# The branch stage of a two-block forward pass, its small units and dense tiles in another order

**Trace summary.** One profiled execution on the slowest core, in us unless ns is written; L12 is line 12 of the kernel. 1 busy time (PEld: TensorE's weight loads), 2 busy tenths in 40 slices (PEclk: granted clock), 3 DMA queues, 4 the chain that ended last, 5 costly groups with the idle time before them and its releaser, 6 DMA issues.

```text
span 1878.2 us, 23836 instructions
## 1 busy us (share of the span) xinstructions
PE 1845.1 (98%) x8578; PEld 1494.6 (80%) x8578; DVE 788.6 (42%) x1295; ACT 706.0 (38%) x948; POOL 907.9 (48%) x710
## 2 busy tenths in 40 slices
PE   8999999999999889999999999999999999999998
PEld 6888888886878657888888888887877888888887
DVE  4222236226666554234222212256656465545312
ACT  6443423222323552234443422245334444444222
POOL 5444445386657424354444454353433454454542
PEclk9999999999999999999999999999999999999999
DMA  5333233253223212233223233232221223223331
GB/s 185 99 101 101 87 100 102 70 147 101 73 90 96 85 45 79 73 119 99 92 93 102 93 93 93 80 120 80 68 79 68 90 90 101 96 94 98 93 94 52
DMA packets 53556, 174.58 MB, mean 93 GB/s; under 512 B 6368, under 2 KB 8672, under 8 KB 53488
## 3 DMA queue, kind: packets, MB, share of 16 engines
q1 hardware_dynamic: 53312, 173.37, 29.0%
q10 hardware_dynamic: 176, 0.30, 0.1%
HBM read 166.56 MB, written 2.10 MB: 90 GB/s over the span
## 4 chain that ended last, share of the span: by engine, by line
PE 96%; DVE 2%; ACT 1%; DMA 0%; issue 0%; SPq 0%; POOL 0%; POOLq 0%; DVEq 0%; ACTq 0%
PE acc L1586 28%; PE acc L1588 28%; PE acc L1587 28%; PE acc L1689 1%; PE acc L1691 1%; PE acc L1690 1%; PE aux L1839 1%; PE aux L1868 1%; PE acc L1990 0%; PE acc L1985 0%; PE acc L1889 0%; PE aux L1828 0%; PE aux L1976 0%; DVE probs L1310 0%; DVE bias L1255 0%; ACT w_hi L654 0%
## 5 line engine op out<-in xcount | busy, mean ns | idle before, releaser
L572 POOL TENSOR_TENSOR w_lo<-w_raw,w_hi 128x512 fp32r<-128x512 f32 x634 | 821.7, 1319 | 934.2 <-ACT w_hi L654 934.2
L1586 PE MATMUL acc<-u_hi,w_lo 128*128 128x512 f32 x1560 | 618.4, 396 | 0.0
L1587 PE MATMUL acc<-u_lo,w_hi 128*128 128x512 f32 x1560 | 608.5, 390 | 0.0
L1588 PE MATMUL acc<-u_hi,w_hi 128*128 128x512 f32 x1560 | 608.4, 390 | 0.0
L654 ACT ACTIVATE w_hi<-w_raw 128x1024 fp32r<-128x1024 f32 (+1 forms) x317 | 326.0, 1033 | 550.3 <-PE acc L1588 474.1
L1586 PEld LDWEIGHTS acc<-u_hi,w_lo 128*128 128x128 f32 x1560 | 293.5, 188 | 71.9 <-issue 9.6
L1588 PEld LDWEIGHTS acc<-u_hi,w_hi 128*128 128x128 f32 x1560 | 293.5, 188 | 62.5
L1587 PEld LDWEIGHTS acc<-u_lo,w_hi 128*128 128x128 f32 x1560 | 293.7, 188 | 61.8 <-issue 2.4
L1586 PE MATMUL acc<-hid_hi,w_lo 128*128 128x512 f32 (+1 forms) x550 | 212.0, 386 | 0.0
L1588 PE MATMUL acc<-hid_hi,w_hi 128*128 128x512 f32 (+1 forms) x550 | 210.6, 383 | 0.0
L1587 PE MATMUL acc<-hid_lo,w_hi 128*128 128x512 f32 (+1 forms) x550 | 208.7, 379 | 0.0
(11 more groups left out here) (328 smaller groups left out, 2074.3 us busy)
## 6 DMA issues: line engine op xcount, KB each, us to landing
w_raw<-in_w_up SPq DMA_DIRECT2D x132, 512.0 KB, 3.5
w_raw<-in_w_mix SPq DMA_DIRECT2D x67, 512.0 KB, 3.9
w_raw<-in_w_down SPq DMA_DIRECT2D x48, 512.0 KB, 3.5
w_raw<-in_w_gla SPq DMA_DIRECT2D x30, 512.0 KB, 3.2
w_raw<-in_w_down SPq DMA_DIRECT2D x24, 384.0 KB, 3.1
w_raw<-in_w_ple SPq DMA_DIRECT2D x10, 512.0 KB, 3.6
tmp<-tmp SPq DMA_DIRECT2D x36, 64.0 KB, 2.0
h<-in_xT SPq DMA_DIRECT2D x8, 256.0 KB, 5.3
```

The costliest lines, as they stand in the source:

```text
L572: ins = pool.tensor_tensor(w_lo[:, slot, part], w_raw[:, slot, part], w_hi[:, slot, part].bitcast(F32), ALU.subtract)
L1586: pe.matmul(o, w_lo[:, slot, columns], x_hi, start=first, stop=False)
L1587: pe.matmul(o, w_hi[:, slot, columns], x_lo, start=False, stop=False)
L1588: return pe.matmul(o, w_hi[:, slot, columns], x_hi, start=False, stop=last)
```

**Timings so far.**

| | before |
|---|---|
| median of three runs | 1882.59 us |
| profiled execution | 1880.03 us, span 1878.2 us |
| TensorE busy | 1845.1 us (98%) |
| VectorE busy | 788.6 us (42%) |
| ScalarE busy | 706.0 us (38%) |
| GpSimd busy | 907.9 us (48%) |
| chain that ended last | PE 96%, DVE 2%, ACT 1% |
| TensorE busy, 375 to 850 us (about the branch stage) | 459.56 of 475.00 us |

**Task.**

```python
h = h + 0.5 * swiglu(rms_norm(h, ffn1_norm[i]), ...)
u = rms_norm(h, mix_norm[i])
z = u @ w_in[i]
(aq, ak, av, iq, ik, iw, rq, rk, rv, rg, ga, gb) = jnp.split(z, split_points, axis=-1)
...
y_a = dsa_attention(aq, ak, av, iq, ik, iw, n_sel)     # index scores, top-k, softmax, values
...
y_r = group_norm_heads(retention(rq, rk, rv), ret_gn[i]).astype(x.dtype) * jax.nn.silu(rg)
merged = jax.nn.sigmoid(ga) * (y_a @ w_branch_a[i]) + jax.nn.sigmoid(gb) * (y_r @ w_branch_b[i])
h = h + merged @ w_out[i]
h = h + 0.5 * swiglu(rms_norm(h, ffn2_norm[i]), ...)   # then a gated side input and the second block
```

**Patch.**

`MIX` has the same steps except for the `to` steps, which cut the dense tiles in other places; the other steps stand in another order. The functions that read the list are as before, and the slabs of weights are packed in the order of the list. The diff, cut to the stretches around the index units, the attention and the end of the stage:

```diff
-       ("rva", 0), ("index", 3, 0), ("index", 3, 1), ("to", 1, "rq", 1), ("index", 3, 2), ("index", 3, 3), ("to", 2, "rq", 1),
-       ("index", 2, 0), ("rq", 1), ("rscore", 0, 0), ("rscore", 0, 1), ("to", 1, "rg", 1, 0), ("topk", 3, 0), ("rscore", 0, 2),
...
-       ("logits", 2, 0), ("wb", 1), ("logits", 2, 1), ("logits", 2, 2), ("logits", 2, 3), ("to", 4, "gb", 2), ("topk", 1, 6),
-       ("to", 6, "gb", 2), ("probs", 0), ("gb", 2), ("topk", 1, 7), ("attend", 3), ("turn", 0, 0), ("attend", 0),
-       ("to", 1, "wb", 2), ("probs", 2), ("gate", "gb", 2), ("wb", 2), ("turn", 2, 0), ("logits", 1, 0), ("turn", 2, 1),
-       ("pv", 2, 0), ("turn", 2, 2), ("pv", 2, 1), ("logits", 1, 1), ("attend", 2), ("logits", 1, 2), ("to", 1, "gb", 3),
-       ("logits", 1, 3), ("gb", 3), ("to", 5, "wb", 3), ("probs", 1), ("to", 7, "wb", 3), ("gate", "gb", 3), ("wb", 3),
...
-       ("gate", "gb", 7), ("wb", 6), ("gb", 7), ("to", 6, "ga", 7), ("gwa", 6), ("to", 7, "ga", 7), ("mg", 6), ("ga", 7),
-       ("to", 6, "wb", 7), ("gate", "ga", 7), ("wb", 7), ("gwa", 7), ("mg", 7), ("wout", 0), ("wout", 1), ("wout", 2),
-       ("wout", 3), ("wout", 4), ("wout", 5), ("wout", 6), ("wout", 7)]
...
+       ("rq", 0), ("to", 3, "rg", 0, 1), ("rot", "rq", 0), ("rg", 0, 1), ("rk", 0), ("rot", "rk", 0), ("rva", 0), ("rq", 1),
+       ("index", 3, 0), ("rscore", 0, 0), ("rscore", 0, 1), ("to", 1, "rg", 1, 0), ("rscore", 0, 2), ("index", 3, 1),
+       ("index", 3, 2), ("index", 3, 3), ("index", 2, 0), ("rscore", 0, 3), ("topk", 3, 0), ("to", 5, "rg", 1, 0), ("ry", 0),
...
+       ("rfin", 3), ("logits", 3, 1), ("logits", 3, 2), ("rlo", 3), ("logits", 3, 3), ("topk", 1, 3), ("to", 2, "wb", 0),
+       ("topk", 1, 4), ("to", 3, "wb", 0), ("logits", 0, 0), ("gate", "ga", 0), ("wb", 0), ("logits", 0, 1), ("logits", 0, 2),
+       ("to", 4, "gb", 1), ("probs", 3), ("gb", 1), ("topk", 1, 5), ("turn", 3, 0), ("gate", "gb", 1), ("turn", 3, 1),
+       ("pv", 3, 0), ("turn", 3, 2), ("pv", 3, 1), ("turn", 3, 3), ("pv", 3, 2), ("logits", 0, 3), ("to", 4, "wb", 1),
+       ("logits", 2, 0), ("to", 5, "wb", 1), ("logits", 2, 1), ("wb", 1), ("logits", 2, 2), ("to", 1, "gb", 2),
+       ("logits", 2, 3), ("to", 2, "gb", 2), ("topk", 1, 6), ("to", 6, "gb", 2), ("probs", 0), ("probs", 2), ("gb", 2),
+       ("topk", 1, 7), ("attend", 3), ("turn", 0, 0), ("gate", "gb", 2), ("to", 2, "wb", 2), ("attend", 0), ("to", 5, "wb", 2),
+       ("turn", 2, 0), ("logits", 1, 0), ("to", 7, "wb", 2), ("turn", 2, 1), ("wb", 2), ("pv", 2, 0), ("turn", 2, 2),
+       ("logits", 1, 1), ("pv", 2, 1), ("logits", 1, 2), ("to", 1, "gb", 3), ("logits", 1, 3), ("to", 4, "gb", 3),
+       ("attend", 2), ("to", 7, "gb", 3), ("gate", "gb", 3), ("gb", 3), ("to", 2, "wb", 3), ("probs", 1), ("wb", 3),
...
+       ("gate", "gb", 6), ("wb", 5), ("gb", 6), ("to", 4, "ga", 6), ("mg", 4), ("mg", 5), ("ga", 6), ("wb", 6),
+       ("gate", "gb", 7), ("wa", 6), ("to", 3, "gb", 7), ("gate", "ga", 6), ("gb", 7), ("to", 3, "wb", 7), ("gwa", 6),
+       ("wb", 7), ("to", 1, "ga", 7), ("mg", 6), ("to", 6, "ga", 7), ("gate", "ga", 7), ("ga", 7), ("gwa", 7), ("mg", 7),
+       ("wout", 0), ("wout", 1), ("wout", 2), ("wout", 3), ("wout", 4), ("wout", 5), ("wout", 6), ("wout", 7)]
```

More of the change, by code:

```diff
@@ L68 @@
 C_ID, C_MASK, C_INV_A, C_INV_R, C_SGN_A, C_SGN_R, NCONST = 0, P, P + CHUNK, P + CHUNK + 1, P + CHUNK + 2, P + CHUNK + 3, P + CHUNK + 4
-MIX = [("rg", 0, 0), ("kk",), ("to", 3, "iq", 0), ("rot", "kk"), ("iq", 0), ("to", 4, "iq", 1), ("rot", "iq", 0), ("iq", 1),
-       ("iq", 2), ("to", 2, "iq", 3), ("rot", "iq", 1), ("to", 6, "iq", 3), ("rot", "iq", 2), ("iq", 3), ("to", 1, "rq", 0),
-       ("rot", "iq", 3), ("rq", 0), ("to", 4, "rg", 0, 1), ("rot", "rq", 0), ("rg", 0, 1), ("rk", 0), ("rot", "rk", 0),
-       ("rva", 0), ("index", 3, 0), ("index", 3, 1), ("to", 1, "rq", 1), ("index", 3, 2), ("index", 3, 3), ("to", 2, "rq", 1),
-       ("index", 2, 0), ("rq", 1), ("rscore", 0, 0), ("rscore", 0, 1), ("to", 1, "rg", 1, 0), ("topk", 3, 0), ("rscore", 0, 2),
[19 rows of a table removed]
-       ("rfin", 3), ("logits", 3, 1), ("logits", 3, 2), ("rlo", 3), ("logits", 3, 3), ("to", 1, "wb", 0), ("topk", 1, 3),
[3 rows of a table removed]
-       ("logits", 2, 0), ("wb", 1), ("logits", 2, 1), ("logits", 2, 2), ("logits", 2, 3), ("to", 4, "gb", 2), ("topk", 1, 6),
-       ("to", 6, "gb", 2), ("probs", 0), ("gb", 2), ("topk", 1, 7), ("attend", 3), ("turn", 0, 0), ("attend", 0),
-       ("to", 1, "wb", 2), ("probs", 2), ("gate", "gb", 2), ("wb", 2), ("turn", 2, 0), ("logits", 1, 0), ("turn", 2, 1),
[11 rows of a table removed]
-       ("wout", 3), ("wout", 4), ("wout", 5), ("wout", 6), ("wout", 7)]
@@ new lines @@
+MIX = [("rg", 0, 0), ("kk",), ("to", 3, "iq", 0), ("rot", "kk"), ("iq", 0), ("to", 5, "iq", 1), ("rot", "iq", 0), ("iq", 1),
+       ("iq", 2), ("to", 3, "iq", 3), ("rot", "iq", 1), ("iq", 3), ("rot", "iq", 2), ("to", 7, "rq", 0), ("rot", "iq", 3),
+       ("rq", 0), ("to", 3, "rg", 0, 1), ("rot", "rq", 0), ("rg", 0, 1), ("rk", 0), ("rot", "rk", 0), ("rva", 0), ("rq", 1),
+       ("index", 3, 0), ("rscore", 0, 0), ("rscore", 0, 1), ("to", 1, "rg", 1, 0), ("rscore", 0, 2), ("index", 3, 1),
+       ("index", 3, 2), ("index", 3, 3), ("index", 2, 0), ("rscore", 0, 3), ("topk", 3, 0), ("to", 5, "rg", 1, 0), ("ry", 0),
[3 rows of a table added]
+       ("rlo", 0), ("rq", 2), ("rscore", 1, 1), ("topk", 3, 5), ("rscore", 1, 2), ("to", 6, "rk", 2), ("rscore", 1, 3),
[15 rows of a table added]
+       ("rfin", 3), ("logits", 3, 1), ("logits", 3, 2), ("rlo", 3), ("logits", 3, 3), ("topk", 1, 3), ("to", 2, "wb", 0),
+       ("topk", 1, 4), ("to", 3, "wb", 0), ("logits", 0, 0), ("gate", "ga", 0), ("wb", 0), ("logits", 0, 1), ("logits", 0, 2),
+       ("to", 4, "gb", 1), ("probs", 3), ("gb", 1), ("topk", 1, 5), ("turn", 3, 0), ("gate", "gb", 1), ("turn", 3, 1),
[16 rows of a table added]
+       ("wout", 0), ("wout", 1), ("wout", 2), ("wout", 3), ("wout", 4), ("wout", 5), ("wout", 6), ("wout", 7)]
```

**Estimate beforehand.** The prediction took TensorE's standstills between dense tiles, in a list executed in order, as the question. Savings of at most 7.5 us, less 2.5 us, left 5 us: 1877.6 us, range 1872.5 to 1883.0.

**Effect.** Run time stayed within half a per cent, down by 0.25%.

| | before | after |
|---|---|---|
| median time | 1882.54 us (8 runs, 1880.46 to 1885.02) | 1877.83 us (8 runs, 1877.25 to 1882.46) |
| ratio | | 0.9975, 95% interval 0.9966 to 0.9984 |
| profiled execution, span | 1880.03 us, 1878.2 us | 1881.33 us, 1879.5 us |
| mean granted TensorE clock of that execution | 0.995 | 0.993 |

A forecast was written before the change was run, and what follows sets the result against it.

The forecast's parts named there:

- The read of rva and the index units: After rva: 10.5 us of TensorE time lost before, an estimated 8.5 us after a whole rq tile covers the read; 2 us saved.
- pace of about 1.5 us for each index addition: After the read of rva, VectorE adds index heads one by one at about 1.5 us.
- The logits of block 2 and the exponentials: Attention: TensorE waits about 1.2 us twice, then eight exponentials precede copies; one, five and three dense blocks save about 2.5 us.
- The logits of block 1 and the transposes of block 2: Attention: attend step moved behind logits waiting 2.2 us saves about 2 us; dense blocks at the transposes about 1 us.
- The deduction of 2.5 us: Taken off the 7.5 us sum, partly because ga 7 ends the stage, its gate chain under seven output projection blocks.
- The way to the other side: VectorE makes bunched index units and new tail wait longer, eating the attention gain: 1887 us; slower by over 0.2%, chance 0.11.

**Why the prediction was right, and which of its steps missed.**

The main cause is that waits of TensorE were filled with dense work, as forecast. By the traces the attention gives 2.7 us (83.7 to 81.0 us from the first logits to the last value matmul, both at 2.4 GHz throughout), the stretch from the last rva matmul to the logits 1.3 us (185.9 to 184.6 us, the latter at full clock; the 3 us at 1.2 GHz of the former fell while the chain ran through VectorE), the end of the stage 0.3 us (112.7 to 112.4 us): 4.3 us. The measured 4.7 us, 1882.54 to 1877.83 us, is that and a share of the clock, which is not measured by itself: the kernel before ran with a mean granted clock of 0.992 or less in 42 of 63 executions, the changed one in 2 of 20, and at like mean clock the medians are between 0.9 us (0.993 and 0.994) and 4.0 us (0.995) apart. The forecast time, 1877.6 us, was nearly met, but some of its steps were not.

- **The read of rva and the index units, forecast 2 us** for a whole dense tile (rq) in front of the index units, which covers VectorE's read of the rva tile. At that place 2.2 us were gained: from the last rva matmul to the point where all ten index heads and four retention scores are done it took 22.98 us before, with ten dense k-blocks, and 20.12 us after, with nine of 0.7 us. But up to the logits only 1.3 us are left, because the new order waits at a place that the forecast does not name. The sum of squares for the group norm of the last retention block now ends on VectorE just before TensorE needs it: in the new list its step stands behind the tile aq 3, and only two k-blocks of ga 0 lie between it and the sum on TensorE, where before the rest of aq 3 and five k-blocks of gb 0 did.

```profile
611.42 1.68 DVE L1283 TENSOR_TENSOR ssum<-y_sq 128x512 f32<-128x512 f32 x1
613.16 1.05 PE L1850 MATMUL aux<-ones,ssum 128*128 128x1 f32 x8 [0.75 <-DVE ssum L1283]
```

All four traces with the new order up to the logits have this wait, of 0.75 to 0.79 us; none of the four with the old order has it.

The forecast's pace of about 1.5 us for each index addition did not hold either: before, seven additions took 9.52 us while GpSimd worked to 449.89 us; after, six took 5.38 us, most of them after GpSimd had ended at 451.27 us. In their place TensorE meets six waits of 0.35 to 0.77 us in front of heads and scores, 3.6 us in all.

VectorE and GpSimd of the kernel before, then of the one after (start, length, engine, instruction):

```profile
442.63 9.52 DVE L1255 SCALAR_TENSOR_TENSOR bias<-tmp,avt,bias 128x512 f32<-128x512 f32 x7
438.51 8.49 POOL L572 TENSOR_TENSOR w_lo<-w_raw,w_hi 128x512 fp32r<-128x512 f32 x6 [1.39 <-ACT w_hi L654]
```
```profile
450.72 5.38 DVE L1256 SCALAR_TENSOR_TENSOR bias<-tmp,avt,bias 128x512 f32<-128x512 f32 x6 [1.91 <-ACT tmp L836]
448.79 2.48 POOL L573 TENSOR_TENSOR w_lo<-w_raw,w_hi 128x512 fp32r<-128x512 f32 x2
```

The Trainium skill, "SBUF — State Buffer", section "SBUF: two separate sides", says that a VectorE operation with two SBUF inputs and a GpSimd operation that reads SBUF exclude each other, the later one waiting for the whole of the other. These rows agree: 1.36 us for an addition beside GpSimd, 0.90 us where it soon ends.

- **The logits of block 2 and the exponentials, forecast 2.5 us** for dense blocks between these logits and ahead of the exponentials. Measured 2.0 us, and by the named means: with the new order of the attention alone, TensorE's two waits between these logits were 0.33 us each instead of 1.22 and 1.19 us, and the one in attend 0 was 0.31 us instead of 1.05 us. From the first logits to the first dense matmul after attend 0 it took 52.77 us before (623.01 to 675.78) and 52.13 us with the new attention alone (625.61 to 677.74), and in the latter six more matmuls of 0.23 us, two k-blocks, were done.

- **The logits of block 1 and the transposes of block 2, forecast 3 us** for moving the attend step of block 2 behind these logits (2 us) and for dense blocks at the transposes (1 us). This is the step that failed. From the end of the stretch just measured to the end of the last dense tile of the attention it took 26.80 us before and 24.71 us after; with the 1.4 us of the two blocks already done, 0.7 us was gained. With attend 2 alone put back ahead of the logits in the changed kernel only 0.3 us was lost (the attention took 82.9 us against 82.6 us, both with about 3.5 us at 1.2 GHz). The error was to read 2.2 us of a chain that passes through ScalarE and VectorE as 2.2 us in which TensorE stands. TensorE's own row in the kernel before shows the true wait:

```profile
689.59 0.50 PE L1586 MATMUL acc<-u_hi,w_lo 128*128 128x512 f32 x1
...
691.27 0.70 PE L1868 MATMUL aux<-akd,q 64*128 64x256 f32 x4 [0.72 <-DVE small L1310]
```

- **The deduction of 2.5 us, partly for a gate chain at the end of the stage.** Nothing was lost there: the end took 112.4 us against 112.7 us. The deduction made up for the third term, which was too large, and for the wait of 0.75 us that was not foreseen, so the sum came out near the measured time partly by luck.

- **The clock, which had no term.** The 63 executions of the kernel before lie between 1878.1 and 1887.2 us, so one trace is a weak base for a forecast of 5 us. The trace read before was at 0.995; only 14 of the 63 executions were at that or above. That the time was met to 0.2 us is luck in this respect too.

- **The way to the other side**, VectorE holding up the four bunched index units and the new end so far that the kernel takes 1887 us, did not come. What VectorE did hold up is the group norm's sum, by 0.75 us.

Why the clock comes down less often with the change is not settled. Filling the wait of 2.6 us behind rva does not bring it about: with that wait filled and the index units in a row, nine of eleven executions were at 0.992 or less, and the time stayed at a ratio of 1.0005. Nor can it be put down to one part of the change: with the new order up to the logits alone none of eleven executions was at 0.992 or less, with the new order of the attention alone one of seven. The mix of units between 445 and 457 us, heads with retention scores and a dense block between against ten heads in a row, is a candidate; no run took it alone, and in one of two traces of the changed kernel the clock fell in this mix too. The Trainium skill, "TensorE: Matmul & The Clock Gate", section "What's actually happening", says that the clock is set by how busy TensorE has lately been. The fall at the logits of block 3, behind 1.13 of 2 us, agrees with it; the fall among the index heads, behind 3.23 of 4 us, where the less busy order kept its clock in that execution, shows that the busy share of the profile is not enough to tell when.

**What to carry to other kernels.**

Where an engine follows a fixed list, a wait is worth what the waiting engine's own timeline shows, not the length of the chain that runs through other engines meanwhile: 2.2 us of chain were 0.72 us of wait. Before two traces are subtracted, compare their granted clocks stretch by stretch, and time the kernel often enough to see whether the executions form groups. A new order can also bring a wait far from the places that it was made for, so look through all waits of the new trace: here 0.75 of 2.2 us went again 150 us later. And filling a wait can leave the time where it was: an order that covered the wait behind rva gained 1.2 us at like clock and nothing in the median.

**What the runs showed of the hardware.**

Half clock costs little where TensorE waits anyway and much where it is dense. The new attention took 81.0 us at 2.4 GHz and 84.8 us with about 10 us at 1.2 GHz, 3.8 us more. The old first half took 185.9 us with about 3 us at 1.2 GHz and 188.8 us with about 14 us, 2.9 us more; the new one took 184.6 us with none and 188.7 us with about 10 us, 4.1 us more. Two stretches (437 to 470 us, then the logits of block 3) of the kernel before in its two profiles, and then of the changed kernel in its two:

```profile
437.00:470.00 33.00, 29.20 (x100) 0.95 0.24 80
...
615.00:640.00 25.00, 20.73 (x91) 1.00 0.33 109
```
```profile
437.00:470.00 33.00, 30.39 (x95) 0.79 0.25 81
...
615.00:640.00 25.00, 21.53 (x86) 0.93 0.36 116
```
```profile
437.00:470.00 33.00, 29.37 (x113) 1.00 0.27 80
...
615.00:640.00 25.00, 21.53 (x74) 0.80 0.27 90
```
```profile
437.00:470.00 33.00, 29.42 (x98) 0.84 0.26 86
...
615.00:640.00 25.00, 20.74 (x81) 0.93 0.36 116
```

The same program met the low clock at different places and for different lengths in its two profiled executions.
